# A chunk's operand load in three column pieces, two of them behind the next chunk's products

## The chip, the cores and the metric

The kernel runs on one core of one Trainium2 chip. The metric is the device time of one execution in microseconds (us). The engines are named as in the profile: PE is the matrix engine (PEld its weight loads), DVE the vector engine, ACT the scalar engine, POOL the general engine, SP the engine that here only issues transfers (DMAs).

## What is computed

One layer of a streaming encoder over 1024 frames of 1024 numbers. A wide input projection feeds three token mixers (a gated delta rule with 4 heads of 128, an RWKV-7 recurrence with 8 heads of 64, a sliding-window attention), whose gated outputs are merged and normalised; then a gated feed-forward part follows. The change lies in the mixers, which run over 16 chunks of 64 frames, one after the other, since each needs the state that the one before left:

```python
t_inv = lax.linalg.triangular_solve(lower + eye, eye, left_side=True, lower=True,
                                    unit_diagonal=True)
...
def step(s, inp):
    q_i, val_i, kc_i, at_i, gl_i, kt_i = inp
    v_new = val_i - jnp.einsum('bhcd,bhde->bhce', kc_i, s)
    o = jnp.einsum('bhcd,bhde->bhce', q_i, s) + jnp.einsum('bhij,bhje->bhie', at_i, v_new)
    s = s * jnp.exp(gl_i)[..., None, None] + jnp.einsum('bhcd,bhce->bhde', kt_i, v_new)
    return s, o
```

The kernel brings the RWKV recurrence into the same chunked form, with a triangular inverse for each chunk.

## The kernel before

The program has three phases. The first projects the input, prepares per-chunk operands and writes them to memory (`opnd`, one block of 128 rows for each chunk, and `xinv`, the pieces of the chunk's triangular inverses). The second, `scan_and_attend`, is the scan over the 16 chunks, with the attention between its products. The third merges the branches and runs the feed-forward part.

In the scan every engine runs a fixed order of instructions, and semaphores join them. The operands of three chunks are held at a time (`DEEP = 3`): chunk c lies in buffer c % 3. The first three chunks are loaded while the first phase still runs. From chunk 3 on, SP waits until the outputs of chunk c - 3 are done (`mm_o`) and then calls `load_chunk` (line 283), which issues ten transfers in a row: the block `op` with columns 0 to 2304 (1152 KB, line 286), then `ar`, `sv`, `wv` twice (lines 289 and 291), then the inverse's pieces, `packed` (line 292) and two corners (line 294). The columns of `op` are, in order, the operands of the RWKV products (up to `W_G` = 1024), of the gated delta rule (up to `W_TG` = 1792) and the token-major ones that POOL scales. Behind the loads of chunks 6 and 10 SP issues the attention's next quarter of keys, values and queries (`load_quarter`, lines 1254 to 1263, seven transfers), behind that of chunk 12 two blocks of weights.

PE's order in iteration c is: `residuals(c)` (lines 1334 and 1339, ends with `mm_r`), the attention's value sums of chunk c - 1, `gdn_scores`, `inverse_second(c)`, `scores`, `solve(c)` (lines 1349 and 1354, ends with `mm_w`), `inverse_first(c + 1)` (line 1316), `rwkv_update(c)` (line 1362), `outputs(c)` (lines 1385 to 1394, ends with `mm_o`), `gdn_update(c)` (line 1373), `blocks(c + 1)` (line 1294), `turn_scores(c)`.

POOL's order in iteration c is: `decay_state(c)` (line 1636, behind the state that chunk c - 1 leaves), then the inverse of chunk c + 1, which waits for `inv_landed` and is put in place by two copies of the corners (line 301) and four of the packed part (line 305), then `token_operands(c + 1)` (line 1628). PE's `inverse_first(c + 1)` waits for these copies:

```python
pe.wait_ge(join_done, c * 2 + 2)
pe.wait_ge(inv_done, c * 4 + 4)
```

ACT copies what `solve(c)` leaves (`solved`, line 1558), which `rwkv_update(c)` waits for. The operands that `landed` counts are first read by PE in `blocks(c)` at the end of iteration c - 1, and by POOL in `token_operands(c)`.

Of the kernel before, what the change touches and what calls it, by code (L numbers as in the profile page):

```python
# [48 lines left out]
W_BK, W_TBK, W_G, W_TG, N_FLAT = 0, 512, 1024, 1792, 2304  # L49
# [75 lines left out]
class Phase(ExitStack):  # L125
# [7 lines left out]
    def sem(self, name):  # L133
        self.sems.append(self.held.enter_context(self.nc.semaphore(name)))
        return self.sems[-1]
# [134 lines left out]
DEEP = 3  # L270
# [9 lines left out]
    return op, ar, sv, wv, packed, corner, inv, join  # L280


def load_chunk(sp, c, tiles, opnd, xinv, landed, inv_landed):
    op, ar, sv, wv, packed, corner, inv, join = tiles
    b, row = c % DEEP, opnd[c]
    sp.dma_start(op[b][:, :], row[:, 0:N_FLAT]).then_inc(landed, 16)
    for e in range(2):
        h, other = rwkv_rows(e), rwkv_rows(1 - e)
        sp.dma_start(ar[b][h, 4 * e:4 * e + 4, :, :].rearrange("p j k s -> p (j k s)"), row[h, W_AR:W_AR + 512]).then_inc(landed, 16)
        for tile in (sv, wv):  # L290
            sp.dma_start(tile[b][other, 4 * e:4 * e + 4, :].rearrange("p j s -> p (j s)"), row[other, W_TV:W_TV + 256]).then_inc(landed, 16)
    sp.dma_start(packed[b][:, :, :, :], xinv[c, :, 0:2]).then_inc(inv_landed, 16)
    for k in (0, 64):
        sp.dma_start(corner[b][k:k + 32, :, :], xinv[c, k:k + 32, 2]).then_inc(inv_landed, 16)


def place_inverse(pool, c, tiles, join_done, inv_done):
    op, ar, sv, wv, packed, corner, inv, join = tiles
    b, d = c % 2, c % DEEP
    for k in (0, 64):  # L300
        pool.tensor_copy(join[b][k:k + 32, :, NB:2 * NB], corner[d][k:k + 32, :, :]).then_inc(join_done, 1)
    pool.wait_ge(join_done, c * 2 + 2)
    for q in range(4):
        rows, t0 = slice(32 * q, 32 * q + 32), NB * (q % 2)
        pool.tensor_copy(inv[b][rows, :, :, t0:t0 + NB], packed[d][rows, :, :, :]).then_inc(inv_done, 1)


def project_and_prepare(nc, home, A, const_dram, dram, keep, work, early, xhi, xlo, par, par_landed, tab):
# [5 lines left out]
    u, rows, egl, opnd, bonus, nt, xinv = dram  # L314
# [47 lines left out]
    with Phase(nc, home) as local:  # L362
# [46 lines left out]
        inv_landed, inv_cleared, inv_stored = sem("inv_landed"), sem("inv_cleared"), sem("inv_stored")  # L409
        early_landed, early_inv, early_cleared, early_join, early_placed = (sem("early_" + n) for n in ("landed", "inv", "cleared", "join", "placed"))  # L410
# [5 lines left out]
        row = lambda n: work[0:GH, r_row[n], :]  # L416
# [57 lines left out]
        def _(sp):  # L474
# [142 lines left out]
                sp.wait_ge(turn_stored[b], 16 * turn_count[b])  # L617
            for c in range(DEEP):
                load_chunk(sp, c, early, opnd, xinv, early_landed, early_inv)
                sp.wait_ge(early_landed, 112 * c + 112)  # L620
                sp.wait_ge(early_inv, 48 * c + 48)
            sp.wait_ge(cols_landed, 16 * 17)

# [562 lines left out]
def token_major(u):  # L1186

    return u[U_SV * P:(U_SV + 1) * P, :].rearrange("p (a d) -> (p a) d", d=P)


def rwkv_rows(e):
    return slice(64 * e, 64 * e + 64)


def scan_and_attend(nc, home, tiles, opnd, xinv, gates_tile, cols, egl_bc, plast, mixed, u, attended, par, tab, const_dram, bw, A, u_last):
# [8 lines left out]
    with Phase(nc, home) as local:  # L1204
# [4 lines left out]
        op, ar, sv, wv, packed, corner, inv, join = tiles  # L1209
# [17 lines left out]
        landed, inv_landed = ([sem(f"{n}{b}") for b in range(DEEP)] for n in ("op_landed", "inv_landed"))  # L1227
        stored = [sem(f"o_stored{b}") for b in range(2)]
        mm_m, mm_a, mm_y, mm_z, mm_r, mm_w, mm_v, mm_s, mm_o = (sem("mm_" + n) for n in "mayzrwvso")
# [19 lines left out]
        @block.sync  # L1249
        def _(sp):  # L1250
            def load_quarter(i):
                t, to = slice(4 * C * i, 4 * C * (i + 1)), slice(C + 4 * C * i, C + 4 * C * (i + 1))
                of_tokens = token_major(u)
                sp.dma_start(values[1][:, 2 * i:2 * i + 2, :], of_tokens[4 * C * i:4 * C * (i + 1)].rearrange("(n p) d -> p n d", p=P)).then_inc(values_landed[i], 16)
                if i:
                    sp.dma_start(values[0][:, 2 * i:2 * i + 2, :], of_tokens[4 * C * i - C:4 * C * i + 3 * C].rearrange("(n p) d -> p n d", p=P)).then_inc(values_landed[i], 16)
                else:
                    sp.dma_start(values[0][rwkv_rows(1), 0, :], of_tokens[0:C]).then_inc(values_landed[0], 16)
                    sp.dma_start(values[0][:, 1, :], of_tokens[C:3 * C]).then_inc(values_landed[0], 16)
                sp.dma_start(attended[:, :, t], u[U_SQ * P:(U_SQ + 4) * P, t].rearrange("(j p) t -> p j t", p=P)).then_inc(at_landed[i], 16)  # L1260
                for g in range(SKV):
                    for e in range(2):
                        sp.dma_start(keys[rwkv_rows(e), g, to], u[U_SK * P + g * SD:U_SK * P + (g + 1) * SD, t]).then_inc(at_landed[i], 16)

            for b in range(DEEP):
                sp.sem_inc(landed[b], 112)
                sp.sem_inc(inv_landed[b], 48)
            for c in range(NCH):
                b = c % DEEP
                if c >= DEEP:  # L1270
                    sp.wait_ge(mm_o, c - DEEP + 1)
                    sp.wait_ge(zt_done, c - DEEP + 1)
                    load_chunk(sp, c, tiles, opnd, xinv, landed[b], inv_landed[b])
                if c in (0, 2, 6, 10):
                    load_quarter((c + 2) // 4)
                if c == 0:
                    sp.dma_start(alibi[:, :], const_dram[:, ALIBI_COL:]).then_inc(alibi_landed, 16)
                if c == 12:
                    for q in range(2):
                        sp.dma_start(w_raw[q][:, :, :], A["w_branch_c"][0][:, q * P:(q + 1) * P].rearrange("(k p) n -> p k n", p=P)).then_inc(bw_landed, 16)  # L1280
            sp.wait_ge(o_done, NCH)
            sp.dma_start(mixed[NCH - 1], o[(NCH - 1) % 2][:, :]).then_inc(stored[(NCH - 1) % 2], 16)

        @block.tensor
        def _(pe):
            def blocks(c):
                d = c % DEEP
                pe.wait_ge(landed[d], c // DEEP * 112 + 112)
                if c:
                    pe.wait_ge(masked, c * 4)  # L1290
                for j in range(4):
                    for e in range(2):
                        h = rwkv_rows(e)
                        last = pe.matmul(ps_m[e][:, j, :, :].rearrange("p k s -> p (k s)"), bk(d)[h, j, :, :].rearrange("p k s -> p (k s)"),
                                         ar[d][h, 4 * e + j, :, :].rearrange("p k s -> p (k s)"), start=True, stop=True)
                last.then_inc(mm_m, 1)
# [321 lines left out]
        @block.gpsimd  # L1618
        def _(pool):
            pool.sem_inc(join_done, 2)  # L1620
            pool.sem_inc(inv_done, 4)
            pool.memset(keys[:, :, 0:C], 0.0).then_inc(padded, 1)
            pool.memset(values[0][rwkv_rows(0), 0, :], 0.0).then_inc(padded, 1)

            def token_operands(c):
                d = c % DEEP
                pool.wait_ge(landed[d], c // DEEP * 112 + 112)
                pool.tensor_tensor(tok_g[c % 2][:, :, :, :].rearrange("p n g d -> p (n g) d"), g_tok(d),
                                   cols[:, c:c + 1, 0:2, :].rearrange("p o n g -> p (o n g)").unsqueeze(2).to_broadcast([P, 4, GD]),
                                   ALU.mult).then_inc(tok_done, 1)  # L1630

            def decay_state(c):
                b = c % 2
                pool.wait_ge(tok_done, c + 1)
                pool.wait_ge(s_g_done, c * 2 + 2)
                pool.tensor_tensor(s_dec[b][:, :, :], s_g[b][:, :, :], egl_bc[:, :, c:c + 1].to_broadcast([P, GH, GD]), ALU.mult).then_inc(dec_done, 1)

            def next_inverse(c):
                d = c % DEEP
                pool.wait_ge(inv_landed[d], c // DEEP * 48 + 48)  # L1640
                pool.wait_ge(dec_done, c)
                place_inverse(pool, c, tiles, join_done, inv_done)
                pool.wait_ge(inv_done, c * 4 + 4)

            token_operands(0)
            for c in range(NCH):
                decay_state(c)
                if c + 1 < NCH:
                    next_inverse(c + 1)
                    token_operands(c + 1)  # L1650
            pool.wait_ge(bw_hi, 2)
            for q in range(2):
                pool.tensor_tensor(wl[q][:, :, :], w_raw[q][:, :, :], as_f32(wh[q][:, :, :]), ALU.subtract).then_inc(bw_lo, 1)
            pool.wait_ge(bw_lo, 2)
            local.sweep(pool)
# [1068 lines left out]
```

## Time and profile before

| | us |
|---|---|
| median of 3 runs | 1821.85 (1819.34 to 1822.85) |
| profiled execution, its own time | 1818.56 |
| its span | 1816.8 |
| PE busy in the span | 1781.5 (98%) |
| the scan, from its first to its last products | about 750 to 922 |

PE's granted clock is at its upper level in the whole span. A row of the timeline or of the groups names the line, engine, operation, and output and inputs; what stands in brackets is how long the engine sat idle ahead of it and which instruction ended that. Starts are from the start of the span.

### The profile page before, as it was taken

To read this page: it belongs to the slowest core of one execution; us is meant where nothing else is said; L and a number is where in the kernel's file an instruction comes from. 1 tells how busy PE (TensorE), PEld (TensorE's weight loads), DVE (VectorE), ACT (ScalarE), POOL (GpSimd) and SP (SyncE) were. 2 spreads that over 40 slices of the span, in tenths; PEclk is the share of its full clock that TensorE was granted. 3 is DMA by queue.
4 is the path that set the end of the run, shared out by engine and by line. 5 is a ranking of instruction groups with operands and counts; after the bars stand their busy time and mean duration, and the time that the engine had idled before them with its cause. 6 is when DMAs were issued, how large, how long until landed. Compare 5 with 4: busy or idle time off the path is not lost. (4 is left out here: it accounts for less than half of the span.)

```text
span 1816.8 us, 28338 instructions
## 1 busy us (share of the span) xinstructions
PE 1781.5 (98%) x11148; PEld 1471.2 (81%) x11148; DVE 1134.2 (62%) x1352; ACT 665.5 (37%) x1126; POOL 586.9 (32%) x420
## 2 busy tenths in 40 slices
PE   8999999999999999899989999999999999999997
PEld 7778788777788888788878778888888888888886
DVE  2856665666419930377768754966666665665577
ACT  3535434244321211265642221343333333344341
POOL 1211222212212322344415552755455554500000
PEclk9999999999999999999999999999999999999999
DMA  7256575225673386478566573225545455489463
GB/s 178 50 111 142 141 183 134 73 75 148 172 200 93 93 178 212 135 227 251 181 227 178 151 229 98 98 70 188 166 133 173 141 175 178 142 276 318 160 229 151
DMA packets 386437, 293.25 MB, mean 161 GB/s; under 512 B 172429, under 2 KB 318413, under 8 KB 384257
## 3 DMA queue, kind: packets, MB, share of 16 engines
q1 hardware_dynamic: 310080, 237.63, 43.9%
q10 hardware_dynamic: 76224, 53.81, 10.3%
q8 instruction: 89, 1.46, 0.4%
q14 instruction: 44, 0.35, 0.1%
HBM read 196.33 MB, written 94.98 MB: 160 GB/s over the span
## 5 line engine op out<-in xcount | busy, mean ns | idle before, releaser
L158 PE MATMUL bank<-xhi,w_hi 128*128 128x512 f32 x960 | 379.0, 395 | 1.4 <-ACT turned L838 0.9
L160 PE MATMUL bank<-xhi,w_lo 128*128 128x512 f32 x960 | 374.4, 390 | 0.0
L159 PE MATMUL bank<-xlo,w_hi 128*128 128x512 f32 x960 | 373.8, 389 | 0.0
L461 POOL TENSOR_TENSOR w_lo<-w_raw,w_hi 128x1024 fp32r<-128x1024 f32 x60 | 168.2, 2804 | 548.4 <-ACT w_hi L845 548.4
L158 PEld LDWEIGHTS bank<-xhi,w_hi 128*128 128x128 f32 x960 | 180.3, 188 | 42.0 <-issue 5.7
L160 PEld LDWEIGHTS bank<-xhi,w_lo 128*128 128x128 f32 x960 | 180.2, 188 | 38.6
L159 PEld LDWEIGHTS bank<-xlo,w_hi 128*128 128x128 f32 x960 | 180.4, 188 | 36.2
L2024 POOL TENSOR_TENSOR ff_ring_lo<-ff_w_sums,ff_ring_hi 128x512 fp32r<-128x512 f32 x88 | 124.9, 1420 | 74.6 <-ACT ff_ring_hi L2299 74.6
L2024 POOL TENSOR_TENSOR ff_ring_lo<-ff_raw,ff_ring_hi 128x512 fp32r<-128x512 f32 x66 | 96.2, 1458 | 151.8 <-ACT ff_ring_hi L2299 151.7
L825 ACT ACTIVATE work<-bank 128x512 f32<-128x512 f32 x68 | 40.7, 599 | 244.1 <-PE bank L160 228.9
L165 PE MATMUL b_ps<-x1hi,ff_ring_hi 128*128 128x512 f32 x264 | 103.0, 390 | 0.0
L167 PE MATMUL b_ps<-x1hi,ff_ring_lo 128*128 128x512 f32 x264 | 102.7, 389 | 0.0
L166 PE MATMUL b_ps<-x1lo,ff_ring_hi 128*128 128x512 f32 x264 | 102.7, 389 | 0.0
L166 PE MATMUL b_ps<-ff_t_lo,ff_ring_hi 128*128 128x512 f32 x264 | 102.7, 389 | 0.0
L825 ACT ACTIVATE raws<-bank 128x512 f32<-128x512 f32 x54 | 32.0, 595 | 138.1 <-PE bank L160 133.5
L2299 ACT ACTIVATE ff_ring_hi<-ff_w_sums 128x512 fp32r<-128x512 f32 x88 | 55.1, 627 | 52.9 <-PE f_ps L167 33.3
L1159 DVE TENSOR_TENSOR work<-work 128x2 f32<-128x2 f32 (+61 forms) x62 | 73.4, 1228 | 0.0
L2565 DVE TENSOR_TENSOR x1lo<-ff_raw,x1hi 128x1024 fp32r<-128x1024 f32 x44 | 53.2, 1222 | 25.0 <-ACT x1hi L2343 24.2
L165 PE MATMUL b_ps<-ff_t_hi,ff_ring_hi 128*128 128x512 f32 x176 | 68.5, 389 | 0.0
L167 PE MATMUL b_ps<-ff_t_hi,ff_ring_lo 128*128 128x512 f32 x176 | 68.5, 389 | 0.0
L845 ACT ACTIVATE w_hi<-w_raw 128x1024 fp32r<-128x1024 f32 x61 | 64.3, 1054 | 5.4 <-DMA w_raw<-in_w_in 5.4
L2343 ACT ACTIVATE x1hi<-ff_raw 128x1024 fp32r<-128x1024 f32 x44 | 46.7, 1062 | 53.1 <-DMA ff_raw<-down_ops 39.7
(416 smaller groups left out, 3966.3 us busy)
## 6 DMA issues: line engine op xcount, KB each, us to landing
w_raw<-in_w_in ACTq DMA_DIRECT2D x61, 512.0 KB, 4.3
hid_ops<-y SPq DMA_DIRECT2D x77, 256.0 KB, 2.9
ff_raw<-hid_ops SPq DMA_DIRECT2D x77, 256.0 KB, 3.8
op<-opnd SPq DMA_DIRECT2D x16, 1152.0 KB, 5.5
u<-work ACTq DMA_DIRECT2D x68, 256.0 KB, 4.2
b_gate<-u SPq DMA_DIRECT2D x24, 512.0 KB, 3.5
ff_raw<-in_ffn_gate SPq DMA_DIRECT2D x22, 512.0 KB, 4.2
ff_raw<-in_ffn_up SPq DMA_DIRECT2D x22, 512.0 KB, 6.0
```

The source lines that it names most:

```text
L158: pe.matmul(out, w_hi, x_hi, start=first, stop=False)
L159: pe.matmul(out, w_hi, x_lo, start=False, stop=False)
L160: return pe.matmul(out, w_lo, x_hi, start=False, stop=last)
L165: pe.matmul(out, w_hi, x_hi, start=new, stop=True, skip_group_check=not new)
L166: pe.matmul(out, w_hi, x_lo, start=False, stop=True, skip_group_check=True)
L167: return pe.matmul(out, w_lo, x_hi, start=False, stop=True, skip_group_check=True)
L461: pool.tensor_tensor(w_lo[b][:, :, :], w_raw[b][:, :, :], as_f32(w_hi[b][:, :, :]), ALU.subtract).then_inc(w_lo_done, 1)
L825: act.activation(to, bank[(done_at[q] - 1) % 3][:, :], form(tile)).then_inc(evac, 1)
L845: act.activation(w_hi[b][:, :, :], w_raw[b][:, :, :], ACT.Copy).then_inc(w_hi_done, 1)
L1159: yield dve.tensor_tensor(prod[:, part, 0:i, 0:i], inv_n[:, part, 0:i, i].unsqueeze(2).to_broadcast([P, g, i, i]), inv_x[:, part, 0:i, 0:i ...
L2024: pool.tensor_tensor(ring_lo[:, i % RING, :], wt[p](f), as_f32(ring_hi[:, i % RING, :]), ALU.subtract).then_inc(w_lo, 1)
L2299: act.activation(ring_hi[:, i % RING, :], wt[p](f), ACT.Copy).then_inc(w_hi, 1)
```

## The change

`load_chunk` issues `op` in three transfers by columns: 0 to 1024 (512 KB), 1024 to 1792 (384 KB) and 1792 to 2304 (256 KB). In the scan it is called with two waits: SP issues the second piece only when `mm_r` has counted chunk c - 2, and the third only when `mm_w` has. The seven counts of 16 on `landed` become nine. The loads of chunks 0 to 2 are in three pieces too, with no waits between.

```diff
-def load_chunk(sp, c, tiles, opnd, xinv, landed, inv_landed):
+PIECES = ((0, W_G), (W_G, W_TG), (W_TG, N_FLAT))
+PER_CHUNK = 16 * (6 + len(PIECES))
+
+
+def load_chunk(sp, c, tiles, opnd, xinv, landed, inv_landed, paces=()):
     op, ar, sv, wv, packed, corner, inv, join = tiles
     b, row = c % DEEP, opnd[c]
-    sp.dma_start(op[b][:, :], row[:, 0:N_FLAT]).then_inc(landed, 16)
+    for n, (first, end) in enumerate(PIECES):
+        if n and paces:
+            sp.wait_ge(*paces[n - 1])
+        sp.dma_start(op[b][:, first:end], row[:, first:end]).then_inc(landed, 16)
     for e in range(2):
...
-                    load_chunk(sp, c, tiles, opnd, xinv, landed[b], inv_landed[b])
+                    load_chunk(sp, c, tiles, opnd, xinv, landed[b], inv_landed[b], ((mm_r, c - DEEP + 2), (mm_w, c - DEEP + 2)))
...
-                pe.wait_ge(landed[d], c // DEEP * 112 + 112)
+                pe.wait_ge(landed[d], PER_CHUNK * (c // DEEP + 1))
...
-                pool.wait_ge(landed[d], c // DEEP * 112 + 112)
+                pool.wait_ge(landed[d], PER_CHUNK * (c // DEEP + 1))
```

The other engines keep their instructions in their order. On SP, one load of the scan was, before:

```order
L286 DMA op<-opnd 128x2304 [waits zt_done,mm_o]
L289 DMA ar<-opnd 64x512
L291 DMA sv<-opnd 64x256
L291 DMA wv<-opnd 64x256
L289 DMA ar<-opnd 64x512
L291 DMA sv<-opnd 64x256
L291 DMA wv<-opnd 64x256
L292 DMA inv_packed<-xinv 128x384
L294 DMA inv_corner<-xinv 32x192 x2
```

and is after the change:

```order
L293 DMA op<-opnd 128x1024 [waits zt_done,mm_o]
L293 DMA op<-opnd 128x768 [waits mm_r]
L293 DMA op<-opnd 128x512 [waits mm_w]
L296 DMA ar<-opnd 64x512
L298 DMA sv<-opnd 64x256
L298 DMA wv<-opnd 64x256
L296 DMA ar<-opnd 64x512
L298 DMA sv<-opnd 64x256
L298 DMA wv<-opnd 64x256
L299 DMA inv_packed<-xinv 128x384
L301 DMA inv_corner<-xinv 32x192 x2
```

The two waits stand ahead of the last piece of `op` and so ahead of the eight rows below it, the inverse's pieces among them, though those rows have no wait of their own. On SP at the load of chunk 6, the attention's quarter behind it and the start of the load of chunk 7, after the change:

```order
L299 DMA inv_packed<-xinv 128x384
L301 DMA inv_corner<-xinv 32x192 x2
L1261 DMA at_values<-u 128x2x128
L1263 DMA at_values<-u 128x2x128
L1267 DMA y<-u 128x4x256
L1270 DMA at_keys<-u 64x256 x4
L293 DMA op<-opnd 128x1024 [waits zt_done,mm_o]
L293 DMA op<-opnd 128x768 [waits mm_r]
L293 DMA op<-opnd 128x512 [waits mm_w]
```

The quarter's rows are what they were, but they too now come behind the waits of chunk 6.

## Rows read from the trace of the kernel before

**Rows 1.** The page, part 1: busy time of each engine, share, instructions.

```profile
PE 1781.5 (98%) x11148; PEld 1471.2 (81%) x11148; DVE 1134.2 (62%) x1352; ACT 665.5 (37%) x1126; POOL 586.9 (32%) x420
```

**Rows 2.** Busy time by stretch of the scan: window, length, engines, clock, DMA.

```profile
750.00:761.00 11.00, 7.35 (x174) 6.60 (x175) 4.94 (x14) 2.06 (x6) 6.00 (x11) 1.00 0.69 212
805.00:816.00 11.00, 10.83 (x237) 9.96 (x236) 8.23 (x26) 6.46 (x22) 4.78 (x8) 1.00 0.81 243
```

**Rows 3.** Timeline of PE, iterations 5 and 6: start, duration, line, products.

```profile
811.25 0.64 PE L1354 MATMUL ps_w<-r_g,zt 64*64 64x128 f32 x8
811.69 0.89 PE L1316 MATMUL ps_yz<-inv,join 64*64 64x64 f32 x24
812.76 0.69 PE L1362 MATMUL ps_r<-wv,op 128*64 128x64 f32 x16 [0.17 <-ACT wv L1558]
...
821.39 0.63 PE L1354 MATMUL ps_w<-r_g,zt 64*64 64x128 f32 x8
822.22 0.91 PE L1316 MATMUL ps_yz<-inv,join 64*64 64x64 f32 x24 [0.20 <-POOL inv L305]
823.07 0.69 PE L1362 MATMUL ps_r<-wv,op 128*64 128x64 f32 x16
```

**Rows 4.** Timeline of ACT: its copy behind solve, iterations 2, 3, 5 and 15.

```profile
781.35 0.78 ACT L1558 ACTIVATE wv<-ps_w 64x256 f32<-64x256 f32 x2 [2.18 <-PE ps_w L1354]
791.48 0.78 ACT L1558 ACTIVATE wv<-ps_w 64x256 f32<-64x256 f32 x2 [2.17 <-PE ps_w L1354]
...
811.92 0.78 ACT L1558 ACTIVATE wv<-ps_w 64x256 f32<-64x256 f32 x2 [2.18 <-PE ps_w L1354]
...
914.69 0.78 ACT L1558 ACTIVATE wv<-ps_w 64x256 f32<-64x256 f32 x2 [2.17 <-PE ps_w L1354]
```

**Rows 5.** Timeline of SP: loads of chunks 3, 7, 9, and the attention's second quarter.

```profile
763.57 0.34 SPq L286 DMA_DIRECT2D op<-opnd  x1
...
768.47 0.89 SPq L294 DMA_DIRECT2D inv_corner<-xinv  x2
...
801.58 0.50 SPq L1254 DMA_DIRECT2D at_values<-u  x1
...
803.15 4.63 SPq L1263 DMA_DIRECT2D at_keys<-u  x4
807.88 0.53 SPq L286 DMA_DIRECT2D op<-opnd  x1
...
825.60 0.34 SPq L286 DMA_DIRECT2D op<-opnd  x1
...
832.09 0.92 SPq L294 DMA_DIRECT2D inv_corner<-xinv  x2
```

**Rows 6.** Timeline of POOL, iteration 6: decay, corners, packed part.

```profile
816.84 1.05 POOL L1636 TENSOR_TENSOR s_dec<-s_g,egl_bc 128x512 f32<-128x512 f32 x1 [4.85 <-DVE s_g L1503]
819.09 0.73 POOL L301 COPY join<-inv_corner 32x192 f32<-32x192 f32 x2 [1.20 <-DMA inv_corner<-xinv]
819.89 2.19 POOL L305 COPY inv<-inv_packed 32x384 f32<-32x384 f32 x4
```

**Rows 7.** Transfers of a stretch: name, queue, count, KB, us from issue to landing.

```profile
inv_corner<-xinv SPq DMA_DIRECT2D x2, 24.0 KB, 4.8
...
inv_corner<-xinv SPq DMA_DIRECT2D x2, 24.0 KB, 3.2
...
at_keys<-u SPq DMA_DIRECT2D x1, 64.0 KB, 2.6
...
mixed<-o ACTq DMA_DIRECT2D x2, 256.0 KB, 2.0
```

**Rows 8.** Timeline of PE: the longest gap of the kind issue in the scan.

```profile
855.38 0.34 PE L1385 MATMUL ps_o<-sv,ar 128*64 128x64 f32 x4 [0.63 <-issue]
```

**Rows 9.** POOL's corner copies (ns, first and last start); SP's last early issue.

```profile
L301 POOL COPY join<-inv_corner x32: 334/340/343, 732.7 to 900.7; 32x192 f32<-32x192 f32 x32
...
705.31 0.90 SPq L294 DMA_DIRECT2D inv_corner<-xinv  x2
```

More of the change, by code:

```diff
@@ L619, in _ @@
                 load_chunk(sp, c, early, opnd, xinv, early_landed, early_inv)
-                sp.wait_ge(early_landed, 112 * c + 112)
+                sp.wait_ge(early_landed, PER_CHUNK * (c + 1))
                 sp.wait_ge(early_inv, 48 * c + 48)
@@ L1265, in _ @@
             for b in range(DEEP):
-                sp.sem_inc(landed[b], 112)
+                sp.sem_inc(landed[b], PER_CHUNK)
                 sp.sem_inc(inv_landed[b], 48)
```

## The prediction

> **What bounds the kernel now.** I read the page first: PE is busy 98% of the span, so time can be lost wherever PE is made to wait, and little can be won anywhere [rows 1]. Then the table by stretches, in the scan, the only phase whose order changes: in a steady stretch PE is busy 10.83 of 11 us, DVE 8.23, POOL 4.78, and the 16 DMA engines 0.81 of the time [rows 2]. The scan is bound by PE's own instructions. Third the period: from one copy behind solve on ACT to the next it is 10.13 us (781.35 to 791.48), and over the thirteen iterations from the second to the last 10.26 on average (133.34 / 13) [rows 4]. The 0.12 between them is gaps, mostly of the kind issue like the 0.63 before line 1385 [rows 8]. So a perfect scan from here on would save about 13 x 0.12 = 1.6 us.
>
> Fourth, who holds PE up, if only a little. In each iteration `rwkv_update` (line 1362) waits 0.17 us for ACT's copy of what solve left, because `inverse_first` of the next chunk (line 1316) fills all but that of ACT's time [rows 3]. And once `inverse_first` itself came late: at 822.22 it waited 0.20 for POOL's copies of the inverse, and the 0.17 was gone in return [rows 3]. POOL's timeline says why: it waited 1.20 us for the corners of chunk 7's inverse [rows 6]. The load of chunk 7 had been issued late, at 807.88, since SP was busy from 801.58 to 807.78 with the attention's quarter [rows 5]. This one late load is the row on which the prediction rests: the inverse's pieces are the first thing of a chunk that is needed, and they are issued last.
>
> **The change, part by part.** Call S the moment when the products of `solve` end and ACT starts its copy, with S(k) in iteration k. `inverse_first(k+1)` starts 0.23 ahead of S(k) in the steady state (811.69 against 811.92) [rows 3, 4].
>
> *The column pieces.* Two more issues per load cost SP some 0.4 us each (0.34 and 0.53 for the block now [rows 5]), between waits, on an engine that idles several us per chunk. The pieces are needed only in `blocks(c)`, at the end of iteration c - 1, more than one period after the last of them. I take them at nothing. In the first phase six more issues, some 3 us, push SP's last early issue from 706 to about 709; POOL reads the first inverse at 732.7 [rows 9]. Nothing again; if that cover of 24 us were gone, the 3 us would show in the scan's start.
>
> *The waits.* The first is harmless alone; the second decides. Behind the wait for `mm_w` of chunk c - 2 stand not only the last 256 KB of `op` but `ar`, `sv`, `wv` and the three pieces of the inverse. The pieces of the inverse of chunk c, so far issued behind the outputs of chunk c - 3, now start after S(c-2), and `inverse_first(c)` wants them in place at S(c-1) - 0.23, which is S(c-2) + 10.13 - 0.23 = S(c-2) + 9.90. What has to fit between:
>
> - D, from the first issue to that of the second corner. Now it is 768.47 + 0.45 - 763.57 = 5.35 at its shortest and 832.09 + 0.46 - 825.60 = 6.95 at its longest [rows 5]. After the change the issue ahead is a transfer of 256 KB where it was 1152 KB, so I go nearer to the short end: 5.7.
> - L, from that issue to the landing. The corners take between 3.2 and 4.8 us now; a transfer of 64 KB issued between two loads took 2.6, and 256 KB with nothing beside it 2.0 [rows 7]. Now the corners follow 1.9 MB issued within 6 us, then only 1.0 MB. I take the lowest value for corners, 3.2; the ends are 2.0 and 4.8.
> - P, from the landing to `inverse_first`: POOL's six copies, 822.22 - 819.09 = 3.13 [rows 3, 6].
>
> The sum is X = 5.7 + 3.2 + 3.13 = 12.03 us, against the 9.90 that are there. `inverse_first` starts 2.13 late; 0.17 of that is the wait of `rwkv_update` that it swallows, so PE loses 1.96. Nothing else on PE can move up, since its order is fixed.
>
> *How often.* The lateness does not repeat in the next chunk: its wait is for S(c-1), which was not late, while S(c) is. With S(c-2) = 0: S(c-1) = 10.13, S(c) = 20.26 + 1.96 = 22.22, PE wants the next inverse at 21.99 and has it at 10.13 + 12.03 = 22.16, late by the 0.17 that costs nothing. So every second chunk pays. The scan loads chunks 3 to 15, and 3, 5, 7, 9, 11, 13 and 15 pay: 7 x 1.96 = 13.7 us.
>
> *The attention's quarters.* Behind the load of chunk 6 SP issues a quarter. Its issues end at S(4) + 5.7 + 0.45 + 6.2 = S(4) + 12.35 (6.2 from 801.58 to 807.78 [rows 5]); two pieces of chunk 7, 0.4 each, make it 13.15, and S(5) is at S(4) + 12.09 since chunk 5 pays. The third piece of chunk 7 starts 1.1 us late: + 1.1. The third quarter, behind chunk 10, I take at nothing; at the length of the second it would be another 1.1. Chunk 7's lateness of today is contained in that, so 0.2 comes off.
>
> Sum: 13.7 + 1.1 - 0.2 = 14.6 us. The profiled execution took 1818.56 (span 1816.8 and 1.8 around it), so its like would take 1833.2. The median of the runs shown is 3.3 above the profiled one: 1836.4. What follows the scan waits for its last outputs, so nothing gives the time back. PE's clock stays where it is: with 3.65 of 11 us idle at the start of the scan the granted clock was 1.00 [rows 2].
>
> With everything at its short end but the landing of 2.0 (5.35 + 2.6 + 3.13 = 11.08) a payment is 1.0 and the whole 7 us; with everything at its long end (6.95 + 4.8 + 3.13 = 14.88) it is 4.8 and 34 us. Both ends for all seven payments are unlikely. The middle of today's issue times, about 6.1, and a landing of 4.2 would give X = 13.4 and 23 us.
>
> **The rivals.**
>
> *The landing at its floor.* If the thinner queue lets the corners land in 2.0 us, as the quiet transfer of 256 KB did [rows 7], and SP issues as fast as in its shortest load, X = 5.35 + 2.0 + 3.13 = 10.48, a payment is 0.41 and the sum 3 us; with D at 5.7 it is 5. That is 1825 to 1827. Against it: while the corners land, `mixed` is stored and the next chunk's first pieces come behind them. The Trainium skill (DMA: Bandwidth & Descriptors, Anatomy of one DMA) fits a fixed 2.0 us plus the bytes at 436 GB/s to each transfer, on another path than this one; for the 24 KB of a corner that is an estimate of 2.06 us, with which the sum would be about 6 us. The corners' rows of 3.2 to 4.8 speak against it, the quiet store's 2.0 for it [rows 7].
>
> *Not slower.* The point from which nothing is paid is X = 9.90 + 0.17 = 10.07, so a landing by 6.94 after S(c-2). It would need the corners issued by 4.9 and landed in 2.0. Then all that is left is the good that spreading might do: less traffic in a lump, hence fewer of PE's gaps, at most the 1.6 us and the 0.2 of chunk 7: 1820 to 1822. For it: the gap of 0.63 falls in a stretch of heavy traffic [rows 8]. Against it: no load in the trace issues its corners in less than 5.35.
>
> *Much slower.* If issues and landings stay at the middle of today's or above, because the third piece and what follows still go out in one lump, X is 13.4 to 14.9 and the time 1845 to 1856. For it: nine of the ten issues are the same as now.
>
> *The waits do nothing*, because SP comes to them after the event. SP reaches the wait for `mm_w` of chunk c - 2 at about S(c-3) + 6.2 + 0.8, which is 3 us ahead of S(c-2); only behind a quarter is it late. I give it no chance of its own.
>
> **How the numbers follow.** The forecast, X from 11.1 to 13.4, 1829 to 1845: 0.65. The floor, 1825 to 1829: 0.12. Much slower, 1845 to 1856: 0.13. Not slower, about 1821: 0.08. Something faster that I don't see: 0.02. The time is that of the likeliest, 1836; the range 1825 to 1847 takes in the forecast, the floor and the start of the much slower case. What a measurement can tell from no change is 0.2%, some 3.6 us: slower by more than that takes the forecast, the much slower case and most of the floor, 0.88; within it 0.09; faster 0.03.
>
> **What would show it.** In the new profile: POOL's corner copies (line 301 here) idle some 2 us for `inv_corner` in about every second iteration, where it was once; PE's `inverse_first` idle for POOL by 1.9 to 2.2 in the same iterations, chunk 7's the longest; periods that alternate between about 12.1 and 10.13; SP's third piece starting with ACT's copy behind solve; landings of the corners near 3. PE's wait for ACT at `rwkv_update` should be gone where `inverse_first` was late. The sum is wrong if the payments come in every chunk (then the next load is held up as well), if the corners land within 2.2 us, or if PE's new idle time falls before `blocks` or `residuals`, which would mean that a piece of the block and not the inverse comes last.

## The result, and the profile after

The changed kernel takes 1839.99 us (median of 4 runs, 1834.58 to 1842.41) where the kernel before takes 1822.14 (4 runs, 1819.34 to 1822.85): a ratio of 1.009 (95% interval 1.0075 to 1.0105), slower by 17.9 us of the medians. 1836 was forecast, 14.6 us slower. The profiled execution took 1834.58 us with a span of 1832.8, 16.0 more than before; its lines show where. (A line of the changed file stands 7 further down than in the rows of before: 1316 is now 1323.)

PE does the same work and its share falls a little, as the page's part 1 of the changed kernel shows (busy time, share of the span, instructions):

```profile
PE 1785.7 (97%) x11148; PEld 1474.0 (80%) x11148; DVE 1142.4 (62%) x1352; ACT 665.9 (36%) x1126; POOL 585.6 (32%) x420
```

ACT's copies behind `solve`, which gave the period [rows 4], in the timeline of the changed kernel, iterations 4 to 9 and the last:

```profile
803.81 0.78 ACT L1565 ACTIVATE wv<-ps_w 64x256 f32<-64x256 f32 x2 [2.17 <-PE ps_w L1361]
815.23 0.78 ACT L1565 ACTIVATE wv<-ps_w 64x256 f32<-64x256 f32 x2 [2.17 <-PE ps_w L1361]
826.10 0.78 ACT L1565 ACTIVATE wv<-ps_w 64x256 f32<-64x256 f32 x2 [2.17 <-PE ps_w L1361]
839.03 0.78 ACT L1565 ACTIVATE wv<-ps_w 64x256 f32<-64x256 f32 x2 [2.17 <-PE ps_w L1361]
849.17 0.78 ACT L1565 ACTIVATE wv<-ps_w 64x256 f32<-64x256 f32 x2 [2.17 <-PE ps_w L1361]
861.39 0.78 ACT L1565 ACTIVATE wv<-ps_w 64x256 f32<-64x256 f32 x2 [2.17 <-PE ps_w L1361]
...
928.79 0.78 ACT L1565 ACTIVATE wv<-ps_w 64x256 f32<-64x256 f32 x2 [2.17 <-PE ps_w L1361]
```

The intervals of the rows that follow one another are 11.42, 10.87, 12.93, 10.14 and 12.22, where the same five were 10.14 to 10.43 before. The last copy comes at 928.79 and came at 914.69 [rows 4]: 14.1 of the 16.0 us are lost by the end of the scan, and the other 1.9 behind it.

The PE rows that answer to [rows 3], of the changed kernel's timeline: `inverse_first` of chunks 6 to 9, and `rwkv_update` behind that of chunk 8, the one that did not wait.

```profile
815.95 0.91 PE L1323 MATMUL ps_yz<-inv,join 64*64 64x64 f32 x24 [0.76 <-POOL inv L312]
828.88 0.92 PE L1323 MATMUL ps_yz<-inv,join 64*64 64x64 f32 x24 [2.82 <-POOL inv L312]
838.79 0.89 PE L1323 MATMUL ps_yz<-inv,join 64*64 64x64 f32 x24
839.86 0.69 PE L1369 MATMUL ps_r<-wv,op 128*64 128x64 f32 x16 [0.17 <-ACT wv L1565]
851.24 0.91 PE L1323 MATMUL ps_yz<-inv,join 64*64 64x64 f32 x24 [2.11 <-POOL inv L312]
```

PE idles ahead of `inverse_first` and POOL's copies of the inverse end that. Where it did not idle there, the 0.17 of waiting for ACT is back. POOL's rows, which answer to [rows 6], of the changed kernel's timeline, for the inverses of chunks 7 and 8:

```profile
825.74 0.73 POOL L308 COPY join<-inv_corner 32x192 f32<-32x192 f32 x2 [3.81 <-DMA inv_corner<-xinv]
...
835.24 0.73 POOL L308 COPY join<-inv_corner 32x192 f32<-32x192 f32 x2 [0.38 <-DMA inv_corner<-xinv]
```

POOL waits for the corners. Over the scan, the table of waits of the changed kernel (who waited for whom: us in total, times, longest) has:

```profile
POOL join L308 <- DMA inv_corner<-xinv: 23.9, 11, 3.8
...
PE ps_yz L1323 <- POOL inv L312: 13.8, 9, 2.8
```

Each stood there with one wait before, of 1.20 and 0.20 us [rows 3, 6]. PE's 13.8 us, less the 0.17 that each of the nine swallows, make 12.3 us of the scan's loss. The transfers of the changed kernel's scan (count, KB, median us to landing) show no piece of the block landing later than the whole block did before (5.4):

```profile
op<-opnd SPq DMA_DIRECT2D x13, 512.0 KB, 4.2
op<-opnd SPq DMA_DIRECT2D x13, 384.0 KB, 5.0
...
op<-opnd SPq DMA_DIRECT2D x13, 256.0 KB, 2.9
...
inv_corner<-xinv SPq DMA_DIRECT2D x26, 24.0 KB, 2.2
```

The same row of the scan of before, and that of the kernel with the split alone (below):

```profile
inv_corner<-xinv SPq DMA_DIRECT2D x26, 24.0 KB, 4.0
...
inv_corner<-xinv SPq DMA_DIRECT2D x26, 24.0 KB, 3.0
```

The corners land sooner than before, 2.2 in the median against 4.0, and the split alone brings part of that. The transfers got faster and the kernel slower, since they start too late.

What the forecast did not have is in the table by stretches of the changed kernel (window, length, engines, granted clock, DMA share, GB/s):

```profile
872.00:874.00 2.00, 0.51 (x17) 0.54 (x19) 1.78 (x6) 1.59 (x7) 1.80 (x4) 1.00 1.01 383
874.00:876.00 2.00, 2.00 (x53) 1.93 (x49) 0.85 (x3) 1.16 (x6) 0.47 (x1) 0.72 0.45 130
876.00:878.00 2.00, 2.00 (x29) 2.00 (x28) 1.16 (x4) 0.70 (x3) 0.00 (x0) 0.50 0.50 147
878.00:880.00 2.00, 2.00 (x31) 1.57 (x28) 0.75 (x2) 0.95 (x3) 0.00 (x0) 0.93 0.44 116
```

Behind the wait that ended at 873.49 the granted clock fell from the upper level (2.4 GHz) to the lower (1.2) for some 3 us, though PE was busy again; a loss of (0.28 + 0.50 + 0.07) x 2 = 1.7 us at full clock. The steady iterations of before have no such stretch. Behind the scan's end both kernels have one, so the clock of before was at its upper level in the whole scan but not, as the text ahead of the prediction has it, in the whole span. It lasts 3.4 us before (from 923.7) and 6.8 now (from 936.3), but PE was busy in only 5.3 of the 6.8, so it costs 1.7 us before and 2.6 now. That is 0.9 of the 1.9 us lost behind the scan; the rest appears only in the last 60 us of the execution, and its cause is not shown. The fall lasts 6.8 us in both profiles of the split alone too, and in one of the two of the fastest kernel below, so its length goes with the execution and not with the change. The same holds for a fall at the scan's start (758 to 764 here).

### The profile page after: what moved, and what is told of

It is laid out like the page before. It is cut to its first block and busy times, and to the rows that moved or that the text cites. A ratio compares the mean times of both kernels' runs of the same rounds, so it can differ in the third digit from the quotient of the medians.

```text
span 1832.8 us, 28370 instructions
## 1 busy us (share of the span) xinstructions
PE 1785.7 (97%) x11148; PEld 1474.0 (80%) x11148; DVE 1142.4 (62%) x1352; ACT 665.9 (36%) x1126; POOL 585.6 (32%) x420
## 5 line engine op out<-in xcount | busy, mean ns | idle before, releaser
L1166 DVE TENSOR_TENSOR work<-work 128x2 f32<-128x2 f32 (+61 forms) x62 | 78.0, 1301 | 0.0
```

The lines of the kernel that those rows point to most:

```text
L1166: yield dve.tensor_tensor(prod[:, part, 0:i, 0:i], inv_n[:, part, 0:i, i].unsqueeze(2).to_broadcast([P, g, i, i]), inv_x[:, part, 0:i, 0:i ...
```

## The experiments

**The split alone.** From the changed kernel, with the waits taken out of the call:

```diff
-load_chunk(sp, c, tiles, opnd, xinv, landed[b], inv_landed[b], ((mm_r, c - DEEP + 2), (mm_w, c - DEEP + 2)))
+load_chunk(sp, c, tiles, opnd, xinv, landed[b], inv_landed[b])
```

> The block in three pieces, with no waits between. Theory (the wait for solve, ahead of the inverse's pieces, is the whole cause): no lateness, 1822 within 2 us, no idle time of inverse_first. Rival A (the thinner transfers themselves cost, by their number or their shorter rows): 1836 to 1840, as after the change. Rival B (PE's clock falls because of how the transfers are spread): in between, with dips of the clock inside the scan though PE is not held up.

Measured: 1820.69 us, 0.999 of the kernel before (0.998 to 0.9999). From chunk 3 on no instance of `inverse_first` waits. The three transfers cost nothing; rival A falls. The granted clock is at its upper level from 283 to 921 us, so rival B falls for the split alone; the next run answers it for the transfers spread by waits.

**Both waits kept, the inverse ahead.**

```diff
+    sp.dma_start(packed[b][:, :, :, :], xinv[c, :, 0:2]).then_inc(inv_landed, 16)
+    for k in (0, 64):
+        sp.dma_start(corner[b][k:k + 32, :, :], xinv[c, k:k + 32, 2]).then_inc(inv_landed, 16)
     for n, (first, end) in enumerate(PIECES):
...
-    sp.dma_start(packed[b][:, :, :, :], xinv[c, :, 0:2]).then_inc(inv_landed, 16)
-    for k in (0, 64):
-        sp.dma_start(corner[b][k:k + 32, :, :], xinv[c, k:k + 32, 2]).then_inc(inv_landed, 16)
```

> The changed kernel, both waits kept, but the three pieces of the inverse issued first of a load, ahead of the first piece of the block. Theory: the inverse is in place long before it is wanted, 1822 within 2 us, and no dip of the clock inside the scan. Rival A (what is late is the block's last piece or ar, sv, wv, wanted by PE in blocks and residuals and by POOL for the token operands): 1836 to 1840, with PE idle at those products.

Measured: 1820.70 us, 0.9987 (0.9978 to 0.9997). From chunk 3 on no instance of `inverse_first` waits; its PE row of chunk 7, where it had waited 2.82:

```profile
822.73 0.96 PE L1323 MATMUL ps_yz<-inv,join 64*64 64x64 f32 x24
```

The granted clock stays at its upper level from 761 to 924 us. The block's last piece, `ar`, `sv` and `wv` are about as late as in the changed kernel; POOL's token operands wait for `wv` four times, 3.1 us in all, and no product of PE waits for any of them. So only three transfers of 240 KB, put behind a wait by their place in SP's order, made the kernel slower.

**The wait without the split.** From the kernel before:

```diff
     sp.dma_start(op[b][:, :], row[:, 0:N_FLAT]).then_inc(landed, 16)
+    if pace:
+        sp.wait_ge(*pace)
...
-load_chunk(sp, c, tiles, opnd, xinv, landed[b], inv_landed[b])
+load_chunk(sp, c, tiles, opnd, xinv, landed[b], inv_landed[b], (mm_w, c - DEEP + 2))
```

> The kernel before with one wait added: the block stays one transfer, issued at once, and the nine transfers behind it wait for solve of chunk c - 2. Theory: from solve to the second corner some 5.5 us (one issue less than the 5.9 measured after the change), 2.9 to land, 3.13 on POOL: 11.5 against 9.90, 1.45 lost in every second chunk, 10 us, and 2 to 4 more where the clock dips: 1832 to 1837. Rival A (the split is the cause): 1822.

Measured: 1835.66 us, 1.007 (1.0053 to 1.0086). Its table of waits in the scan (its lines stand 2 further down than before):

```profile
POOL join L303 <- DMA inv_corner<-xinv: 23.2, 12, 3.6
...
PE ps_yz L1318 <- POOL inv L307: 11.8, 9, 2.7
```

The loss is there without any split.

**The third piece later, behind the outputs.**

```diff
-((mm_r, c - DEEP + 2), (mm_w, c - DEEP + 2))
+((mm_r, c - DEEP + 2), (mm_o, c - DEEP + 2))
```

> The changed kernel with the third piece behind the outputs of chunk c - 2 instead of its solve, 3.3 us later. Theory, with its own point about alternation: these outputs come behind inverse_first, so a late inverse now delays the next load too and every chunk pays: a period of 3.35 + 12.2 = 15.55 where it was 10.13, 13 x 5.4 = 70 us, 1892 (1885 to 1900). If only every second chunk paid, as with the wait for solve: 7 x 5.4 = 38, 1860. Rival A (the split): 1840, no change against the changed kernel.

Measured: 1912.6 us, 1.049 (1.0474 to 1.0506), 89 us slower than before. Every chunk pays, as the theory has it: ACT's copies behind `solve` in its timeline come every 16.8 to 19.2 us, and every one of the 13 inverses is waited for. The copies of iterations 2 to 4 and 15:

```profile
782.98 0.78 ACT L1565 ACTIVATE wv<-ps_w 64x256 f32<-64x256 f32 x2 [2.17 <-PE ps_w L1361]
800.01 0.78 ACT L1565 ACTIVATE wv<-ps_w 64x256 f32<-64x256 f32 x2 [2.18 <-PE ps_w L1361]
817.03 0.78 ACT L1565 ACTIVATE wv<-ps_w 64x256 f32<-64x256 f32 x2 [2.18 <-PE ps_w L1361]
...
1008.04 0.78 ACT L1565 ACTIVATE wv<-ps_w 64x256 f32<-64x256 f32 x2 [2.17 <-PE ps_w L1361]
```

The period is (1008.04 - 782.98) / 13 = 17.31 on average, but 15.55 was worked out. The rest is in its PE rows, the first of the 13 waits here, and in its stretches:

```profile
788.18 1.55 PE L1323 MATMUL ps_yz<-inv,join 64*64 64x64 f32 x24 [5.24 <-POOL inv L312]
```

```profile
784.00:786.00 2.00, 0.00 (x0) 0.00 (x0) 0.44 (x2) 1.80 (x10) 0.82 (x3) 0.80 0.92 373
786.00:788.00 2.00, 0.00 (x0) 0.00 (x0) 0.00 (x0) 0.00 (x0) 1.82 (x4) 0.50 0.06 25
788.00:790.00 2.00, 1.82 (x30) 1.73 (x32) 0.00 (x0) 0.00 (x0) 1.08 (x2) 0.50 0.00 0
790.00:792.00 2.00, 2.00 (x44) 2.00 (x42) 1.11 (x3) 0.00 (x0) 0.00 (x0) 0.50 0.00 0
792.00:794.00 2.00, 2.00 (x40) 1.83 (x38) 1.02 (x5) 0.95 (x4) 0.00 (x0) 1.00 0.03 8
```

PE idles 5.2 us, the clock falls meanwhile, and the first products behind the wait run at half of it: `inverse_first` takes 1.55 us where it takes 0.89. This comes 13 times, once for each of the 13 loads, with waits of 4.7 to 6.3 us. Thirteen periods make 13 x (17.31 - 10.13) = 93 us, by which the profiled execution's span is longer (1910.3 against 1816.8). Of each 7.18, some 5.1 are the wait (5.29 on average, less the 0.17 that it swallows), near the 5.4 worked out, and some 2.1 the clock: PE was busy for 4.3 us at the lower level behind each wait, on average, and half of that is lost. The clock is what the expectation lacked.

**The third piece earlier, behind the residuals.**

```diff
-((mm_r, c - DEEP + 2), (mm_w, c - DEEP + 2))
+((mm_r, c - DEEP + 2), (mm_r, c - DEEP + 2))
```

> The changed kernel with the third piece behind the residuals of chunk c - 2, as the second is, 3.5 us ahead of its solve. Theory: 12.2 - 3.5 = 8.7 us of the 10.07 that cost nothing, so no payment but behind the attention's quarters, where SP comes some 2.7 us late to the third piece (chunks 7 and 11: 1 to 1.5 each): 1823 to 1826. Rival (every wait on SP ahead of the inverse costs): 1836.

Measured: 1825.68 us, 1.0018 (1.0009 to 1.0027). `inverse_first` waits 1.69 us for chunk 7, 1.59 for chunk 11 and 0.36 once more, and nowhere else. The three, less 0.17 each, make 3.1 us, what was lost by the medians (1825.68 against 1822.57). So a wait on SP costs by how late it is, and 3.5 us earlier is early enough except behind the attention's quarters (chunks 7 and 11) and, by 0.2, for chunk 15.

**Both waits kept, the inverse directly behind the third piece.** The three lines of the inverse stand behind the loop over the pieces and ahead of `ar`:

```diff
         sp.dma_start(op[b][:, first:end], row[:, first:end]).then_inc(landed, 16)
+    sp.dma_start(packed[b][:, :, :, :], xinv[c, :, 0:2]).then_inc(inv_landed, 16)
+    for k in (0, 64):
+        sp.dma_start(corner[b][k:k + 32, :, :], xinv[c, k:k + 32, 2]).then_inc(inv_landed, 16)
     for e in range(2):
```

> The changed kernel, both waits kept, with the three pieces of the inverse directly behind the third piece of the block, ahead of ar, sv and wv. Theory: it is the six issues between that make the inverse late: 1.5 us of issues, 2.9 to land, 3.13 on POOL make 7.5 of 10.07, and even 2 us later behind a quarter nothing is paid: 1820 to 1823. Rival (the wait for solve alone is too late for the inverse): 1834 to 1840.

Measured: 1826.31 us, 1.0017 (1.0006 to 1.0028). Eleven of the thirteen inverses come in time, behind the same wait for `solve`: it is the six issues between that cost the rest. The expectation missed the two behind the quarters. Its table of waits:

```profile
POOL join L308 <- DMA inv_corner<-xinv: 7.5, 2, 3.9
...
PE ps_yz L1323 <- POOL inv L312: 5.5, 2, 2.9
```

I had counted SP's lateness there (2 us; it was 2.1 and 2.8), but the landing as if the queue were thin. Behind a quarter SP finds both events past, all three pieces go out at once, and the inverse lands behind 1152 KB: the second corner took 5.2 and 4.5 us where 2.9 was counted, and came 2.5 and 2.2 us behind the third piece where 1.5 was. In both places the clock falls too (periods of 14.56 and 14.15 us).

**The inverse first, and nothing else.** From the kernel before, the three lines of the inverse ahead of the block:

```diff
+    sp.dma_start(packed[b][:, :, :, :], xinv[c, :, 0:2]).then_inc(inv_landed, 16)
+    for k in (0, 64):
+        sp.dma_start(corner[b][k:k + 32, :, :], xinv[c, k:k + 32, 2]).then_inc(inv_landed, 16)
     sp.dma_start(op[b][:, :], row[:, 0:N_FLAT]).then_inc(landed, 16)
```

> The kernel before, unsplit and without waits, with the three pieces of the inverse issued first of a load. It takes away the 0.2 us that chunk 7 loses today: 1822, 0.9985 to 1.001 of the kernel before. If the 0.1% by which the split with the inverse ahead came out faster is due to the place of the inverse, this shows it too (0.998 to 0.9995); if it is due to the pieces, this shows none of it.

Measured: 1828.17 us, 1.0027 (1.0017 to 1.0038). Neither of the two expected outcomes came. No inverse is late, but PE has gaps in which it waited for nothing that the profile shows, three of its five in the timeline:

```profile
788.83 0.27 PE L1373 MATMUL ps_r<-w_g,tok_g 64*128 64x128 f32 x1 [0.62 <-issue]
...
830.80 0.27 PE L1373 MATMUL ps_w<-w_g,tok_g 64*128 64x128 f32 x1 [1.49 <-issue]
...
873.23 0.32 PE L1394 MATMUL ps_o<-w_g,attn 128*64 128x128 f32 x1 [1.70 <-issue]
```

Before, the longest was 0.63 [rows 8]. Behind the one of 1.70 the clock falls as well.

**The inverse first, split, without waits; and two kernels again.** The first is the kernel with the inverse ahead, called without the waits; the second is that kernel itself; the third is the split alone.

> The inverse first of a load, then the block in three pieces, with no waits. The unsplit kernel with the inverse first lost 0.27% to gaps of PE of the kind issue (up to 1.7 us). Theory: the gaps come where much traffic is queued at once, so without the waits they stay: 1.001 to 1.003. Rival (it is the length of the block's rows, which the split shortens): no such gaps, 0.998 to 0.9995.

> The kernel with both waits and the inverse issued ahead of the first piece, again, to see beside the kernel without the split whether its 0.13% is real: 0.998 to 0.9995 if so, 1.000 if it was chance. By the theory no more than 1.8 us (0.1%) can be won in the scan.

> The split alone, again: 0.998 to 1.000 of the kernel before if its 0.1% is real. If it stays there while the kernel with the inverse first and the split does not, it is the place of the block in the queue that brings PE's gaps, and not the split that takes them away.

Measured: 1825.15 us, 1.0013 (1.0002 to 1.0024), with gaps of the kind issue of 1.16, 0.87, 1.48 and 1.81; 1820.27, 0.9984 (0.9974 to 0.9993), with one gap of 0.80; 1821.27, 0.9994 (0.9985 to 1.0002), with one of 1.74. By these profiles, one for each run, the gaps come with the inverse first and the block behind it in one go, split or not; with the block paced they are nearly gone. The kernel with both waits and the inverse ahead is thus the fastest, by some 0.15% twice, though what brings that gain is not shown; for the split alone a gain is not established.

What PE lacks in these gaps the traces tell. The profile lists on its queue q8 transfers of the kind "instruction", 89 of 16 KB in each trace, beside 22798 records of PE's products and weight loads: 256 records to a transfer. The twelve traces have 15 gaps of the kind issue, from 0.16 to 1.81 us long. The number of PE's records ahead of each leaves 193 or 194 when divided by 256, so all stand at the same place of such a block, and each ended 1.26 to 1.58 us after one of these transfers did. The one of 1.70 above, for instance, ended at 873.23, and the transfer at 871.72. That PE waits there for its next instructions is read from these two regularities; no run was made to test it, nor why the transfer did not come earlier. The gaps fall in stretches in which the DMA engines are loaded or have just been, so that the traffic delays it is likely and not shown.

## Why the prediction was right, and where not

**What decides: right.** The late inverse, behind a wait that it does not need, is the cause: the wait alone brings the loss (1.007), the split alone does not, and with the inverse put ahead of the waits the loss is gone.

**X, the 12.03 us from `solve` to `inverse_first`: right as a sum, in part by luck.** For chunk 6, SP's rows of the changed kernel's timeline have the third piece and the corners:

```profile
803.80 0.32 SPq L293 DMA_DIRECT2D op<-opnd  x1
...
809.83 0.89 SPq L301 DMA_DIRECT2D inv_corner<-xinv  x2
```

ACT's copy behind `solve` of iteration 4 starts at 803.81, the third piece goes out with it, as forecast, and `inverse_first` starts at 815.95, 12.14 later. Over the nine that waited X was 11.4 to 12.4, and 13.65 for chunk 7, whose third piece SP issued 1.64 late. P is 828.88 - 825.74 = 3.14 (chunk 7) where 3.13 was taken. D, taken at 5.7, was 6.05 on average over the thirteen loads (5.15 to 6.88), with SP's delays of up to 1.3 us still there under the smaller transfer. The landing, taken at 3.2, was 2.6 on average for the second corner, 2.2 in the median (1.7 to 3.8). The two errors are opposite, and their sum is only 0.3. Landings within 2.2 us were one of the forecast's signs that the sum is wrong; 14 of the 26 corners showed it, and the longer D covered it.

Three readings of before were loose. The 3.2 to 4.8 us of the corners were medians of two loads; single corners took 2.7 to 5.5. The shortest D was not 5.35: for the load of chunk 6 it was 5.24. And of the 1.6 us that gaps, mostly of the kind issue, were said to cost, the one gap of that kind makes 0.63. None of them moves the forecast.

The rival of the landing at its floor did not come: D was longer than it wanted, and 12 of the 26 corners took 2.2 to 3.8 us. The Trainium skill (DMA: Bandwidth & Descriptors, Anatomy of one DMA) fits 2.0 us plus the bytes at 436 GB/s to a transfer on another path, which made an estimate of 2.06 us for a corner. The trace agrees for about half of the corners (14 of 26 landed in 1.7 to 2.2 us), and not for the others.

**How often: the sum nearly, the pattern not.** Seven payments of about 2 were forecast, in every second chunk. From chunk 7 on it went that way (2.82, none, 2.11, none, 1.67, none, 1.66, none, 1.18). But chunks 3 to 6 waited 1.27, 1.01, 1.30 and 0.76, each a part: chunk 3's corners landed in 2.0, so it paid less than its share, the next event came less late, and the rest fell to chunk 4. Two neighbours share one payment (2.28 and 2.06 us together). The run with the wait for the outputs shows the reason for the alternation from the other side: where the event waited for lies behind `inverse_first`, every chunk pays.

**Behind the quarters: right for chunk 7**, which waited 2.82, or 2.65 without the 0.17, near the 1.96 + 1.1 worked out, though SP was 1.64 late and not 1.1, and chunk 6 had taken a part of the payment. Chunk 11 paid nothing extra, as forecast.

**The step that failed: "PE's clock stays where it is".** I had drawn it from one stretch of one execution, the scan's start [rows 2]. At that same place, behind a wait for `at_keys`, the clock fell in seven of the twelve traces, the changed kernel's among them (waits of 2.2 to 3.3 us), and did not in five, that of before among them (2.4 to 3.1). The changed kernel's trace has a fall of the clock behind one of the nine waits, 1.7 us. So the scan's 14.1 us are not the forecast's 14.6 with a small error: PE's waits are 12.3, 2.3 less than forecast, most of it at chunks 11, 13 and 15, and the clock, taken at nothing, brings most of the rest. That the two nearly cancel is luck. In the run with the long waits the fall behind each wait is shown, 13 times. For the other executions of the changed kernel there are only mean clocks: 0.995 in the fastest (1834.58), and 0.993, 0.992 and 0.994 in the other three (1837.98, 1841.99 and 1842.41). A mean lower by 0.001 is 1.8 us of the span, if PE was busy, so falls of the clock can be all of the extra 3.4 us at 1837.98 and most of the 7.4 at 1841.99, but by this only some 2 of the 7.8 at 1842.41. So why the median lies 4 us above the forecast is not shown.

**The cover of the pieces: right.** No engine waits for a piece of the block, and the early issues of the first phase do not show.

## What to carry to other kernels

The wait on SP held back everything behind it, so the question is not whether the transfer that is paced can bear it but what else stands there, and when the most urgent of that is wanted; here moving three small transfers ahead of the wait turned 0.9% lost into 0.15% won. Work the chain out from the event waited for to the consumer, with the number of issues between, and look whether that event itself lies behind the consumer: here every round paid if it did, and two rounds shared one payment if not. And add to a wait of the matrix engine the clock that it may cost behind it, here 1.7 us or nothing for a wait of about 2 us. When a gap has no cause on the page, look at the transfers of the kind "instruction" just before it.

## What the runs showed of the hardware

- Waits of 4.7 to 6.3 us on PE brought the granted clock down to 0.50 each time, 13 of 13, and it stayed down while PE was busy again; `inverse_first` took 1.55 us in place of 0.89. Of waits between 0.8 and 2.8 us in the changed kernel, one of nine was followed by such a fall, that of 1.67 and not that of 2.82, so the price of a short wait varies by some 1.7 us.
- The kernel with the inverse behind the third piece, in which two waits of about 2.7 us come, spread from 1821.34 to 1831.31 over ten executions, and its mean clock from 0.998 in the fastest to 0.991 in the slowest.
- A transfer of 24 KB took 4.0 us in the median (2.7 to 5.5) with 1.9 MB issued ahead of it in one go, 3.0 with the same bytes and the block in three pieces, and 2.2 with two of the pieces issued well ahead. Issuing it took about 0.45 us in all three, with single delays of up to 1.6 us.
- The place of one large transfer in its queue changes gaps of PE for which the page names no cause: five of 0.5 to 1.7 us with the block issued 1.5 us later, against one of 0.63 before. All 15 such gaps in the traces stand at the same place of 256 records of PE, and end 1.26 to 1.58 us after a 16 KB transfer of the kind "instruction".
